# The stores of the split weight units in block 0 move from SyncE's queue to ScalarE's

### Which function is being tuned?

```python
z = rmsnorm(x, g_mix_pre) @ w_in             # 1024 x 3080
mix = jnp.concatenate([a, hm], axis=-1) @ w_out   # conv group a, mLSTM group hm
x = x + rmsnorm(mix, g_mix_post)
up = rmsnorm(x, g_ffn_pre) @ w_up            # 1024 x 5632
up, ffn_buf_new = causal_dwconv(up, ffn_buf, w_conv_ffn, b_conv_ffn)
f = jax.nn.gelu(up[..., :D_FF], approximate=True) * up[..., D_FF:]
x = x + rmsnorm(f @ w_down, g_ffn_post)
x = x + (p @ w_ple) * jax.nn.sigmoid(rmsnorm(x, g_ple) @ w_ple_gate)
```

### What does the change do?

SyncE's program loses the stores (`keep`); ScalarE's has them. The store of the unit two back is issued in `high_part`, behind that unit's waits and just ahead of its copy. Where the next unit is not one to be split, the last two are stored behind the copy, and the last two of all at the end of block 0.

```diff
--- before.py
+++ after.py
@@ -516,13 +516,6 @@
                 sp.dma_start(w_raw[:, r % RAW, :], t["w_units"][source_of(split_at(r), False)]).then_inc(
                     s_raw[r % RAW].sem, 16)
 
-            def keep(r):
-
-                split_done(r)
-                u = split_at(r)
-                sp.dma_start(w_kept[source_of(u, False)], w[:, u % RING, :, :].bitcast(F32).rearrange("p s e -> p (s e)")).then_inc(
-                    s_kept[u % RING].sem, 16)
-
             def kept(u):
                 sp.wait_ge(s_kept[u % RING].sem, 16 * stores_before(u))
 
@@ -561,11 +554,8 @@
                 for u in ready[:1]:
                     load_kept(u)
                 load_raw(r)
-                keep(r - RAW)
                 for u in ready[1:]:
                     load_kept(u)
-            for r in range(SPLITS - RAW, SPLITS):
-                keep(r)
             def load_next(blk, u):
 
                 sp.wait_ge(s_proj.sem, s_proj.done(blk, UNIT_ENDS[False][0][UNITS + u - RING][0] + 1))
@@ -981,13 +971,25 @@
             act.sem_inc(s_yout.sem, s_yout.unit)
             act.wait_ge(s_setup.sem, SETUP)
 
+            def keep(r):
+
+                u = split_at(r)
+                act.wait_ge(s_w[u % RING].sem, s_w[u % RING].done(0, u // RING + 1))
+                act.dma_start(w_kept[source_of(u, False)], w[:, u % RING, :, :].bitcast(F32).rearrange("p s e -> p (s e)")).then_inc(
+                    s_kept[u % RING].sem, 16)
+
             def high_part(u):
 
                 r = SPLIT_NTH[u]
                 act.wait_ge(s_raw[r % RAW].sem, 16 * (r // RAW + 1))
                 if u >= RING:
                     act.wait_ge(s_kept[u % RING].sem, 16 * stores_before(u))
+                if u - 2 in SPLIT_NTH and u - 1 in SPLIT_NTH:
+                    keep(r - 2)
                 fn(w[:, u % RING, 0, :], w_raw[:, r % RAW, :], ACT.Copy).then_inc(s_hi.sem, 1)
+                if u + 1 not in SPLIT_NTH and r < SPLITS - 1:
+                    keep(r - 1)
+                    keep(r)
 
             def split_next(blk, split, g):
 
@@ -1502,6 +1504,8 @@
                                   x[:, 4 * half:4 * half + 4, :]).then_inc(s_yout.sem, 16)
 
             program(0, False, split=True)
+            keep(SPLITS - 2)
+            keep(SPLITS - 1)
             for blk in range(1, NBLK - 1):
                 program(blk, False)
             program(NBLK - 1, True)
```

### Where does the old version spend its time?

One profiled execution on the slowest core, in us unless ns is written; L12 is line 12 of the kernel. 1 busy time (PEld: TensorE's weight loads), 2 busy tenths in 40 slices (PEclk: granted clock), 3 DMA queues, 4 the chain that ended last, 5 costly groups with the idle time before them and its releaser, 6 DMA issues.

```text
span 2809.4 us, 37471 instructions
## 1 busy us (share of the span) xinstructions
PE 2710.0 (96%) x14657; PEld 2605.9 (93%) x14657; DVE 1701.6 (61%) x3648; ACT 914.6 (33%) x1851; POOL 225.7 (8%) x93
## 2 busy tenths in 40 slices
PE   6989999999999999999999999999999999899998
PEld 6879999988999999998999999999999998799998
DVE  6976677775646846536566655555766636472644
ACT  5344433444532112424321223443112325211113
POOL 4322433412000000000000000000000000000000
PEclk9999999999999999999999999999999999899999
DMA  8746889987456666574666666556666576366665
GB/s 283 284 158 244 314 324 337 327 301 265 179 214 232 232 230 234 200 278 163 227 231 231 234 225 220 227 201 225 229 236 224 213 279 143 128 249 227 237 226 194
DMA packets 109563, 660.57 MB, mean 235 GB/s; under 512 B 20283, under 2 KB 20927, under 8 KB 39631
## 3 DMA queue, kind: packets, MB, share of 16 engines
q1 hardware_dynamic: 100238, 628.84, 62.6%
q10 hardware_dynamic: 9152, 29.36, 2.8%
HBM read 533.04 MB, written 125.11 MB: 234 GB/s over the span
## 4 chain that ended last, share of the span: by engine, by line
PE 74%; DVE 8%; DMA 8%; ACT 4%; POOL 3%; issue 1%; POOLq 0%; SPq 0%; DVEq 0%; ACTq 0%
PE proj L635 23%; PE proj L636 22%; PE proj L637 22%; DMA w_raw<-in_w_units 7%; POOL w_split L619 3%; ACT w_split L990 1%; DVE mix_room L1578 1%; DMA w_split<-w_kept 1%; DVE cv L1700 1%; PE m L752 1%; DVE small L1797 1%; PE m L668 1%; PE m L792 1%; DVE w_split L2162 1%; PE m L798 1%
## 5 line engine op out<-in xcount | busy, mean ns | idle before, releaser
L635 PE MATMUL proj<-h_split,w_split 128*128 128x416 f32 x2720 | 977.6, 359 | 22.0 <-DVE h_split L1583 7.1
L636 PE MATMUL proj<-h_split,w_split 128*128 128x416 f32 x2720 | 953.9, 351 | 0.0
L637 PE MATMUL proj<-h_split,w_split 128*128 128x416 f32 x2720 | 948.6, 349 | 0.0
L635 PE MATMUL proj<-f_split,w_split 128*128 128x416 f32 x1568 | 565.1, 360 | 32.9 <-DVE f_split L1832 11.6
L636 PE MATMUL proj<-f_split,w_split 128*128 128x416 f32 x1568 | 552.5, 352 | 0.0
L637 PE MATMUL proj<-f_split,w_split 128*128 128x416 f32 x1568 | 549.2, 350 | 0.0
L635 PEld LDWEIGHTS proj<-h_split,w_split 128*128 128x128 f32 x2720 | 511.2, 188 | 37.6 <-issue 19.9
L637 PEld LDWEIGHTS proj<-h_split,w_split 128*128 128x128 f32 x2720 | 512.1, 188 | 9.8
L636 PEld LDWEIGHTS proj<-h_split,w_split 128*128 128x128 f32 x2720 | 512.7, 188 | 3.0 <-issue 0.8
L635 PEld LDWEIGHTS proj<-f_split,w_split 128*128 128x128 f32 x1568 | 296.2, 189 | 54.1 <-DVE f_split L1832 15.1
L1700 DVE SCALAR_TENSOR_TENSOR cv<-a_ext,vecs,cv 128x416 f32<-128x416 f32 (+1 forms) x510 | 315.2, 669 | 0.0
(11 more groups left out here) (270 smaller groups left out, 2184.8 us busy)
## 6 DMA issues: line engine op xcount, KB each, us to landing
w_split<-w_kept SPq DMA_DIRECT2D x432, 1024.0 KB, 4.8
w_kept<-w_split SPq DMA_DIRECT2D x108, 1024.0 KB, 7.8
w_raw<-in_w_units SPq DMA_DIRECT2D x108, 512.0 KB, 5.7
x_resid<-in_x ACTq DMA_DIRECT2D x5, 1664.0 KB, 12.5
out_y<-x_resid ACTq DMA_DIRECT2D x8, 832.0 KB, 9.0
rows<-in_x ACTq DMA_DIRECT2D x4, 832.0 KB, 8.1
w_raw<-in_x ACTq DMA_DIRECT2D x3, 832.0 KB, 11.5
qkv<-in_p ACTq DMA_DIRECT2D x5, 416.0 KB, 5.3
```

The lines of the kernel that those rows point to most:

```text
L635: mm(dst, w_hi, a_hi, start=first, stop=False)
L636: mm(dst, w_hi, a_lo, start=False, stop=False)
L637: return mm(dst, w_lo, a_hi, start=False, stop=last)
```

### What were the times without the change?

| | |
|---|---|
| the profiled execution, time | 2811.34 us |
| its span | 2809.4 us |
| mean granted clock of TensorE | 0.993 of full speed |
| busy: PE, PEld, DVE, ACT, POOL | 96%, 93%, 61%, 33%, 8% |
| HBM read, written | 533.04 MB, 125.11 MB |
| chain that ended last: PE, DVE, DMA, ACT, POOL | 74%, 8%, 8%, 4%, 3% |
| of it: DMA w_raw<-in_w_units, POOL L619, ACT L990 | 7%, 3%, 1% |

### Did it help?

New time over old: 1.0247, so slower.

The kernel after the change takes 2878.8 us (median of 4 runs, 2878.05 to 2879.62) against 2806.37 us before (median of 4 runs, 2803.95 to 2808.06): a ratio of 1.0247, 95% interval 1.0231 to 1.0264. By the two medians it is slower by 72 us. The profiled execution has a span of 2876.1 us (before 2809.4), 66.7 us more; the mean granted clock is 0.987 (before 0.993).

What follows compares the result with a forecast made beforehand. The prediction took block 0's dense part to be bound by the weight split at some 4.7 us a unit; a 5.2 us store landing adds 0.5 us over 85 units, 43 us, for 2850 us, 8 times in 10 between 2818 and 2915.

Steps and rivals of the forecast that it cites:

- What bounds block 0: Dense part of block 0: the weight split, not TensorE, sets the end; 9.22 us chain, two buffers, some 4.7 us a unit.
- the new chain: Block 0: high half n waits for store n-3, issued just ahead of high half n-1; each unit lasts at least one landing.
- Direction: Whole kernel: slower at 0.83, the same at 0.08, faster at 0.09.
- The landing of a store: Dense part of block 0: 5.2 us, estimated between 6.3 us beside a raw load and a 4.8 us load back alone.
- What a unit costs beyond the landing: Dense part of block 0: nothing added to the 5.2 us landing, so 0.5 us more than 4.7 for each unit.
- The count of 85: Block 0: roughly 85 units run at the dense pace, each 0.5 us longer, 43 us.
- The quicker raw load: Block 0, strongest way to faster: raw load lands in 4.2 us instead of 5.55, store in 4.5; 2797 us.
- The issue on ScalarE: Block 0: ScalarE's issuing time, about 0.37 us ahead of each high half; no term or chance in the prediction.

### Why was the prediction right, and where its sum was off?

**What bounds block 0, and the new chain: right.** The prediction said that raw load, high half and low half set the pace, and that the change puts a new chain in their place: the high half of unit n waits for the store of unit n-3, issued only just ahead of the high half of unit n-1, so that only one store is under way and a unit lasts one landing. That is the main cause of the measured 72 us. In 300 to 600 us of the kernel after, none of 54 stores is issued before the one ahead of it has landed; in the kernel before, all 61 are. In 52 of the 61 steps between high halves 36 and 97 the next high half begins within 0.6 us of the landing, and a unit takes 5.52 us on average, 4.80 before. With the store moved ahead of the two waits, on the same queue and for the same units, the kernel took 2821.8 us; with the last two stores besides on SyncE's queue 2809.9 us, a ratio of 1.0014 (1.0002 to 1.0026) to the kernel before. With all stores on SyncE's queue, each issued one unit later, it took 2893.4 us. So it is the moment of issue that costs the time; what the queue costs by itself is at most 7 us, the upper end of that interval.

**Direction: right. Size: too small.** 2850 us was predicted, inside a range of 2818 to 2915; 2878.8 was measured. The sum had 43 us, from 85 units at 0.5 us each. Its terms against the traces:

- The landing of a store was put at 5.2 us, and it was 5.2 on average over the stores of these 61 steps. The reason given for it, that the raw load mostly falls between two stores, was wrong: the next store goes out 0.07 us after the landing of the one before, so there is no gap to fall into, and the size came out in part by luck. The store issued at 353.52 us was under way together with the raw loads issued at 352.89 and 357.52 and took 8.0 us; the next, issued at 361.56, met only the last 1.1 us of a raw load and took 3.9.
- What a unit costs beyond the landing was put at nothing. It was 0.07 us from the landing to the next issue, and 0.24 us on average from the nine steps in which the high half came 1.3 to 3.3 us after the landing: in eight of them ScalarE was only then done with the work ahead in its program, in one the raw load was last. So a unit took 5.52 us. Before it took 4.80 (the prediction had 4.7), which makes 0.72 us more a unit, not 0.5.
- The count of 85 is near the 87 steps outside the mixer and the load-backs, but the extra time does not show evenly in them: 61 steps between high halves 36 and 97 have 43.8 us, 17 at the beginning 5.9 us (0.35 each), together 49.7 us. The last nine steps won 2.8 us back.
- What the prediction left out is the rest. Around the two places where halves are loaded back, 8.0 and 4.3 us are lost. At the end of block 0 the last two stores stand behind the outputs in ScalarE's program, and the first loads of block 1 wait for them: 7.8 us between the two traces, 4 to 10 us when these two stores alone went back to SyncE's queue (2870.9 us). After subtraction of 0.3 us in the mixer and of the 2.8 us, the terms give 66.7 us, the difference of the two spans.

The losses at the load-backs weren't tried alone, and their cause is open. With the store ahead of the waits they are mostly still there: from high half 31 to 36 it is 67.6 us (60.9 before, 69.0 after the change), from 97 to 98 24.2 us (22.1 and 26.5). So waiting for one store at a time is not the whole of them.

**The quicker raw load: right, and hidden.** The raw load went from 5.7 to 4.1 us. In the kernel after it could not help, since the raw load had nearly left the chain (1% of the span). With the store ahead of the waits it was in the chain again: the 61 steps between high halves 36 and 97 took 4.69 us a unit where they took 4.80, 6.6 us in all, and 4.70 once more in the kernel whose last two stores went back to SyncE's queue. What was won there was lost at the load-backs. The prediction named this as the way to a faster kernel, of 2797 us. It exists but is small: PE is busy in all of 300 to 400 us in that kernel (97.53 us before), so TensorE's own pace is close. No kernel tried was faster than the one before.

**The issue on ScalarE: rightly left out.** A small DMA issued by ScalarE ahead of nearly each high half, 0.33 us each in the chain, with all stores on SyncE's queue, gave a ratio of 1.0010 (0.9996 to 1.0024): no cost that can be told from zero, and 7 us at most.

The Trainium skill's page "DMA: Bandwidth & Descriptors" says in "Issuing engines are not separate DMA queues" that DMAs started from several engines run on the same 16 DMA engines and interleave, and that this saves only the time to start them. The runs agree within 0.3%: with 106 of 108 stores on the other queue, but issued in time, the ratio is 1.0014 (1.0002 to 1.0026).

### What carries over to other kernels?

In this kernel a DMA issue inherited every wait that stood ahead of it in its engine's program. Before moving a store, write down for each buffer who waits for its landing, and work out the time from its issue to the instruction that waits. Between a store's issue and the high half in its slot lay 10.4 us on average in the kernel before (high halves 40 to 97), and a landing of 7.9 us was hidden. In the kernel after it was 5.9 us, and a landing of 5.2 set the pace; with the stores on SyncE's queue one unit later it was 7.6 us, and a landing of 7.4 did. A median landing that gets shorter is no gain if the transfer has moved into the chain; look at the chain, and at whether DMA and TensorE both have idle time (75% and 90% busy in 300 to 400 us here).

### What did the runs show of the hardware?

- A 1 MB store from the local memory to HBM, issued by ScalarE at 305.4 us of the kernel after, landed in 3.9 us with no raw load under way; the one issued at 353.5 us took 8.0 us, with two 512 KB raw loads under way on the other queue. The Trainium skill's page "DMA: Bandwidth & Descriptors" says in "Queues, rings and completion order" that each DMA engine takes turns between the queues that it has work for, packet by packet. The spread agrees with such sharing, but no run here changed the packets or the turns.
- With store and raw load on two queues and the store ahead of ScalarE's waits, the median raw load lands in 5.1 us and the median store in 4.9 us in 300 to 400 us, against 5.8 and 7.9 with the store right behind the raw load on one queue; the DMA engines are 95% busy there, at 345 GB/s (before 92%, 336 GB/s).
- Where TensorE waited for weights, its granted clock was a little lower: in 300 to 400 us of the kernel after its mean is 0.98, and before it was 1.00. It is at its upper level of 2.4 GHz there but for one short time at 1.2 GHz, behind the wait for the store that took 8.0 us: in 360 to 370 us PE is busy for 6.79 us, and the mean granted clock is 0.84.
- Over the whole span PE is busy for 2725.2 us where it was 2710.0, for the same 14657 matmuls. Up to the last high half of block 0 it is 633.1 us where it was 619.0. In most of that time the landing of the stores set the pace; what the lower clock costs by itself wasn't tried.
